# Attention on one core: value products in 64-column halves, probability sums in 32-column quarters, reciprocal on a square tile

### What does this kernel compute?

```python
def one_block(qblk):
    s = jnp.einsum('bqhd,bkhd->bhqk', qblk, k).astype(jnp.float32) * scale
    p = jax.nn.softmax(s, axis=-1).astype(v.dtype)
    return jnp.einsum('bhqk,bkhd->bqhd', p, v)
```

### What does the change do?

The f32 product with 128 stationary columns (64 of values, 64 of ones) and 512 streamed columns is cut up. Values: two products, each with 64 stationary columns and 256 streamed columns, one that writes PSUM partitions 0 to 63 (the first half of the queries) and one that writes 64 to 127 (the second half). Sums: four products, each with 32 stationary columns of ones and 128 streamed columns, to the four quarters of the partitions. They are issued for three key tiles at a time, values first. The order of the turn changes: groups 0, 1 and 2 of the value products stand behind score groups 1, 3 and 5, then come groups 3 and 4, the transposes of the maximum, group 5, and the transposes that spread it. The reciprocal goes from 64 x 512 to 128 x 128, and the one multiply of 64 x 512 becomes eight of 32 x 128.

```diff
--- before.py
+++ after.py
@@ -959,6 +959,7 @@
 
 
     NB, QB = SEQ // 512, 512
+    HB = QB // 2
     BLOCKS = H * NB
     G = 3
     GROUPS = T // G
@@ -974,6 +975,7 @@
         mq = sb("max_cols", [P, 4])
         mrep = mx[:, 1, :].rearrange("p (c n) -> p c n", c=4)
         o_sb = sb("out_T", [64, QB])
+        inv = sb("sums_inverse", [P, P])
         banks = [ctx.enter_context(nc.psum_tensor(f"abank{b}", [P, 512], F32)) for b in range(8)]
         kq_loaded, v_loaded = ParitySignal(nc, ctx, "head_kq_loaded", 3), ParitySignal(nc, ctx, "head_v_loaded")
         ones_set = ctx.enter_context(nc.semaphore("ones_set"))
@@ -1060,26 +1062,39 @@
                     m = pe.transpose(banks[4][:, c * P:(c + 1) * P], mrep[:, c, :], perm["ident"][:, :])
                 m.then_inc(sg["max_psum"].sem, 1)
 
+            def weighted(u, j, b, g):
+                ps, p = banks[5 + j % 2], sc[j % 2]
+                if g == 0:
+                    sg["out"].wait(pe, b - 2)
+                sg["probs"].wait(pe, b, g + 1)
+                for kt in range(g * G, (g + 1) * G):
+                    for half in range(2):
+                        pe.matmul(ps[64 * half:64 * half + 64, 0:HB], v1[u][:, kt, 0:DV], p[:, kt, half * HB:(half + 1) * HB],
+                                  start=(kt == 0), stop=(kt == T - 1), skip_group_check=True)
+                for kt in range(g * G, (g + 1) * G):
+                    for c in range(4):
+                        m = pe.matmul(ps[32 * c:32 * c + 32, HB:HB + P], v1[u][:, kt, DV:DV + 32], p[:, kt, c * P:(c + 1) * P],
+                                      start=False, stop=(kt == T - 1), skip_group_check=True)
+                return m
+
             def turn(pair, j, b, more):
                 nxt = (j + 1) % (2 * NB)
                 u, nu = j // NB % 2, nxt // NB % 2
                 if more and nxt % NB == 0:
                     head_ready(pair * 2 + 1 if nxt == NB else pair * 2 + 2, nu)
-                for kt in range(T):
-                    if more and kt < GROUPS:
-
+                for g in range(GROUPS):
+                    if more:
                         for s in range(G):
-                            score(nu, nxt % NB, b + 1, kt * G + s)
-                    if kt == 0:
-                        sg["out"].wait(pe, b - 2)
-                    if kt % G == 0:
-                        sg["probs"].wait(pe, b, kt // G + 1)
-                    m = pe.matmul(banks[5 + j % 2][:, :], v1[u][:, kt, :], sc[j % 2][:, kt, :], start=(kt == 0), stop=(kt == T - 1))
-                    if more and kt == 11:
-                        max_rows(b + 1)
-                    if more and kt == 14:
-                        max_spread(b + 1)
-                m.then_inc(sg["out_psum"].sem, 1)
+                            score(nu, nxt % NB, b + 1, g * G + s)
+                    if g % 2:
+                        weighted(u, j, b, g // 2)
+                weighted(u, j, b, 3)
+                weighted(u, j, b, 4)
+                if more:
+                    max_rows(b + 1)
+                weighted(u, j, b, 5).then_inc(sg["out_psum"].sem, 1)
+                if more:
+                    max_spread(b + 1)
 
             sg["rounded"].wait(pe, 0)
             sg["rest"].wait(pe, 0)
@@ -1160,9 +1175,14 @@
                 ps = banks[5 + j % 2]
                 sg["out_psum"].wait(dve, b)
                 sg["out_stored"].wait(dve, b - 1)
-                dve.reciprocal(o_sb[:, :], ps[64:128, :]).then_inc(sg["out"].sem, 1)
+                dve.reciprocal(inv[:, :], ps[:, HB:HB + P]).then_inc(sg["out"].sem, 1)
                 sg["out"].wait(dve, b, 1)
-                dve.tensor_tensor(o_sb[:, :], ps[0:64, :], o_sb[:, :], ALU.mult).then_inc(sg["out"].sem, 1)
+                for c in range(4):
+                    for d in (0, 32):
+                        r = 64 * (c // 2) + d
+                        x = dve.tensor_tensor(o_sb[d:d + 32, c * P:(c + 1) * P], ps[r:r + 32, c % 2 * P:(c % 2 + 1) * P],
+                                              inv[32 * c:32 * c + 32, :], ALU.mult)
+                x.then_inc(sg["out"].sem, 1)
 
             def turn(pair, j, b, more):
                 for g in range(2, GROUPS):
```

### What did one profiled run look like?

The page is one execution under the profiler, slowest core; times in us unless marked ns, Lnnn a source line. Parts: engine busy times, 40 slices in busy tenths (PEclk is TensorE's granted clock), DMA queues, the critical chain, the costliest instruction groups (busy, mean ns, idle before and its releaser), DMA issues. The chain is left out here.

```text
span 3360.5 us, 43682 instructions
## 1 busy us (share of the span) xinstructions
PE 3048.0 (91%) x14565; PEld 2160.1 (64%) x14565; DVE 2038.4 (61%) x2743; ACT 1360.2 (40%) x2061; POOL 350.1 (10%) x380
## 2 busy tenths in 40 slices
PE   6799999999888699999999999799399999999992
PEld 1355555555588455555555555588298989999992
DVE  1133333333377589888888888454766766667663
ACT  0133333333222456556656655211244444444442
POOL 0011111111154000000000000122011111111011
PEclk9899999999877799999999999899599999999996
DMA  8511121111221201101101100433366776767666
GB/s 319 156 63 62 65 68 62 62 62 56 89 88 63 56 4 32 33 4 32 33 5 31 32 5 5 150 131 128 123 201 202 212 213 201 215 209 233 203 178 238
DMA packets 254672, 363.14 MB, mean 108 GB/s; under 512 B 36436, under 2 KB 170583, under 8 KB 252888
## 3 DMA queue, kind: packets, MB, share of 16 engines
q1 hardware_dynamic: 245336, 327.97, 30.5%
q0 software_dynamic: 9216, 33.56, 4.5%
HBM read 279.65 MB, written 81.83 MB: 108 GB/s over the span
## 5 line engine op out<-in xcount | busy, mean ns | idle before, releaser
L479 PE MATMUL bank<-w_in_sb,h_T 128*128 128x512 f32 (+1 forms) x1440 | 609.8, 578 | 2.1 <-DVE h_T L628 2.1
L1649 PE MATMUL ebank<-gathered_T,w_gate_up 128*128 128x256 f32 x4608 | 558.3, 283 | 11.5 <-issue 5.4
L1649 PEld LDWEIGHTS ebank<-gathered_T,w_gate_up 128*128 128x128 f32 x4608 | 554.7, 191 | 13.9 <-issue 7.9
L1040 PE MATMUL abank<-head_qT,head_kT 96*128 96x512 f32 x1728 | 503.0, 437 | 58.6 <-DVE head_qT L1130 35.4
L1077 PE MATMUL abank<-scores,head_v 128*128 128x512 f32 x1152 | 540.5, 597 | 2.8 <-ACT scores L1111 2.8
L1040 PEld LDWEIGHTS abank<-head_qT,head_kT 96*128 96x128 f32 x1728 | 332.9, 194 | 221.5 <-issue 82.3
L479 PEld LDWEIGHTS bank<-w_in_sb,h_T 128*128 128x128 f32 x1440 | 270.4, 191 | 299.3 <-issue 299.1
L1111 ACT ACTIVATE scores<-scores 128x1536 f32<-128x1536 f32 x192 | 287.0, 1495 | 350.1 <-DVE scores L1157 350.1
L1157 DVE TENSOR_TENSOR scores<-scores,abank 128x1536 f32<-128x1536 f32 x192 | 324.7, 1743 | 58.9 <-PE abank L1060 58.9
L1105 ACT ACTIVATE scores<-abank 128x512 f32<-128x512 f32 x576 | 317.2, 610 | 45.7 <-PE abank L1040 39.5
L1077 PEld LDWEIGHTS abank<-scores,head_v 128*128 128x128 f32 x1152 | 215.5, 191 | 176.2 <-issue 157.7
(11 more groups left out here) (255 smaller groups left out, 3114.7 us busy)
## 6 DMA issues: line engine op xcount, KB each, us to landing
w_gate_up_whole<-in_w_exp_gate SPq DMA_DIRECT2D x48, 1024.0 KB, 5.5
w_gate_up_whole<-in_w_exp_up SPq DMA_DIRECT2D x48, 1024.0 KB, 8.2
w_down_whole<-in_w_exp_down SPq DMA_DIRECT2D x192, 256.0 KB, 4.2
ada_w<-in_w_ada SPq DMA_DIRECT2D x12, 2048.0 KB
scratch_ret<-ret_rows SPq DMA_DIRECT2D x72, 256.0 KB, 2.5
x_tile<-in_x_all SPq DMA_DIRECT2D x18, 512.0 KB
w_in_sb<-in_w_in SPq DMA_DIRECT2D x4, 2048.0 KB, 18.6
chunk_qk<-scratch_ret SPq DMA_DIRECT2D x16, 512.0 KB
```

What stands on the lines that cost most here:

```text
L479: m = pe.matmul(banks[bank][:, 0:n], hT[u][:, k, :], w_in[:, k, lo:lo + n], start=(k == 0), stop=(k == KD - 1))
L1040: m = pe.matmul(banks[kt % 3][:, :], kT[u][:, kp, k], qT[u][:, qp, q], start=(n == 0), stop=(n == 2))
L1649: x = pe.matmul(banks[f % 3][:, j * CAP:(j + 1) * CAP], w_gu[c][:, wp, j, k, o:o + P], xsT[:, xp, k, :], start=(k == 0 and n == 0), stop=( ...
```

### What were the times without the change?

| what | value |
|---|---|
| time, median of 3 runs | 3365.13 us (3362.68 to 3367.17) |
| span of the profiled execution | 3360.5 us |
| attention, first to last value product | about 1140 to 2111 us of the span |
| TensorE busy over the whole span | 3048.0 us, 91% |
| VectorE busy over the whole span | 2038.4 us, 61% |
| ScalarE busy over the whole span | 1360.2 us, 40% |

### What happened to the run time?

Change in run time: +2.0%.

The changed kernel takes 3429.0 us (median of 4 runs, 3421.93 to 3442.29) against 3366.15 us for the kernel before it: ratio 1.0202, 95% interval 1.0175 to 1.0228. It is 63 us slower.

The account below looks back on a forecast made before the run. Attention was taken as held by TensorE and VectorE at once, VectorE's chain filling the 30.3 us block. Gains of 0.7 and 0.6 us, together 1.3 us a block, 43 us over 32 blocks, gave 3322 us, range 3285 to 3425.

Parts of the forecast that it names:

- VectorE's chain fills the period: Attention: VectorE's serial chain takes the whole 30.3 us block, 25.9 us busy, the rest mostly waits; TensorE is busy 28.9 us.
- the pieces would run side by side: TensorE's value product, 16.9 us a block: halves need 8.4 us, quarters 4.2 us if all four overlap.
- the 4.2 us: TensorE time freed per attention block by overlapping pieces; about half expected to go on many small records and shape changes.
- the 27 us a block: TensorE's expected time per attention block after the change, under VectorE's chain.
- The stronger rival: Value sums: only neighbours overlap, two deep, nothing freed; period near 32 us, 3410 us; no own chance, slower overall 0.40.
- The output step: VectorE, each block: reciprocal falls from 3.36 to about 0.95 us, multiply rises from 0.68 to 2.4 us; net gain 0.7 us.
- The step that failed: VectorE's wait for the second transposes shrinks by about 0.6 us a block, with cheaper key tiles ahead of them.
- changes of shape that cost more: TensorE's array changes shape about 17 times a block; in the rival case each costs about 0.1 us.

### Why the kernel became slower, and where the prediction went wrong

I had forecast a gain of 43 us, from a shorter output step on VectorE and a shorter wait for the second transposes of the maximum, with TensorE's cheaper value products out of the way. The kernel lost 63 us. The forecast was wrong.

The main cause is the place of the transposes of the maximum in TensorE's order. The change moved them one group of three key tiles back: the first set from behind group 3 (key tile 11) to behind group 4, the second from behind group 4 to behind group 5, the last. VectorE, whose serial chain sets the pace, waits for both, and its wait for the first set rose from 1.65 to 2.60 us a block. With the transposes moved forward by one group and all else of the change kept, that wait was 0.75 us a block and the kernel took 3355.9 us instead of 3429.0; with the kernel before and only its transposes moved back by three key tiles it took 3473.4 us instead of 3363.9. The cost of the late place is thus 73 us with the pieces, 80 us with undivided products in threes (3463.2 against 3382.8 us), and 109.5 us with single key tiles. Of the 73 us, the wait for the first set accounts for 59 (2.60 against 0.75 us a block, 32 blocks) and VectorE's wait for scores for 18 (2.12 against 1.55 us a block), by the profiled executions.

From one kernel to the next the loss splits into three terms, 64 us together: value products in threes with the transposes behind groups 3 and 4 cost 18 us (3365.0 to 3382.8 us), of which some may lie behind the attention; the pieces with their output step gain 27 us (3382.8 to 3355.9); the late transposes cost 73 us (3355.9 to 3429.0).

The prediction's steps, one by one:

- That VectorE's chain fills the period and TensorE is just beneath it: borne out. With the transposes forward, an added VectorE operation of 0.74 us a block cost 37.5 us in all, 1.17 us a block.
- That the pieces would run side by side, with about half of the 4.2 us that this frees on TensorE in a block eaten by their overhead: right for the pieces. Three key tiles went from 2.57 us to 2.24 us, 2.0 us a block. TensorE did not come down to the 27 us a block that I had forecast, though: it was busy 29.1 us in the changed kernel, at a granted clock of 0.93, against 28.95 us before at 0.98; with the transposes forward it was 27.7 us, at 0.98. The stronger rival, that neighbours alone overlap and nothing is freed, did not happen: the 24 sum records of a group take 0.79 us from the start of the first to the start of what follows (1617.61 to 1618.40), 33 ns each, while 128 columns at the rate of the undivided record (0.43 us for 512) would be 107 ns. The sums overlap more than three deep, the value pieces 1.8 deep (12 records in 1.45 us, 121 ns each, against 214 ns for 256 columns). With the period near 32 us this rival gave 3410 us, and the period came out at 31.82 us; that is chance, as its cause was another.
- The Trainium skill's page "TensorE: Matmul & The Clock Gate", section "Measured speedup vs the span model", gives 2.38 times for three column tiles at 512 columns; this trace has about 3.2 times for four, so it agrees in kind.
- The output step: forecast to save 0.7 us a block, it saved 0.81 us (reciprocal 3.36 to 0.95 us, multiply 0.68 to 2.28 us). Right. The forecast's own sum was rounded loosely: 0.7 and 0.6 us over 32 blocks are 42 us, not 43.
- The step that failed: that the waits for the transposes would shrink, by 0.6 us a block, because cheaper key tiles stand ahead of the second set. The prediction looked only at the interval from the first set to the second, and that fell by 0.20 us only (3.02 to 2.82 us in the block shown), as did the wait for the second set, by 0.19 us a block. It left out how much TensorE has to do between the last scores and the first set: nine key tiles where seven stood, 6.72 us now against 6.01 us, although each key tile is cheaper. The wait for the first set grew by 0.95 us a block.
- A term that was missing altogether: with the value products in threes the scores of the next block reach VectorE later. Its wait for scores in the maximum rose from 0.52 to 2.12 us a block. It was already 1.97 us with undivided products in threes and forward transposes, so it comes with the grouping. That threes push the score groups apart is my reading of it; no run isolates it.
- The range reached up to 3425 us, but for another reason: little or no gain from the pieces, and changes of shape that cost more. The loss did not come from there, as the pieces gained 27 us.

About TensorE's clock: in attention the mean granted clock fell from 0.98 to 0.93 of 2.4 GHz. It was near half of it (1.2 GHz) behind some idle stretches. In this block of the changed kernel TensorE had stood idle for 5.17 us; the granted clock was then 0.63 and 0.52 in two stretches of 4 us, and 18 score products took 7.42 us, against 4.37 us for the next 18:

```profile
1629.30 7.42 PE L1042 MATMUL abank<-head_qT,head_kT 96*128 96x512 f32 x18 [5.17 <-DVE head_qT L1145]
1638.88 4.37 PE L1042 MATMUL abank<-head_qT,head_kT 96*128 96x512 f32 x18
...
1628.00:1632.00 4.00, 2.71 (x6) 2.15 (x7) 3.88 (x10) 0.60 (x1) 0.00 (x0) 0.63 0.00 0
1632.00:1636.00 4.00, 4.00 (x11) 3.12 (x10) 3.96 (x5) 3.05 (x4) 0.00 (x0) 0.52 0.15 33
```

I had taken the clock for more than half of the loss. With added products in the idle stretches the clock was 0.98 again, and the kernel took 3429.95 us against 3429.0 us. So filling the idle time wins nothing; as the added products take TensorE's time themselves (busy 904.78 against 859.03 us in 940 us), what the lower clock alone costs stays open. Whatever it costs is contained in the 73 us of the late transposes, as the clock is 0.98 with them forward. The Trainium skill's page "TensorE: Matmul & The Clock Gate", section "Why this matters for your kernels", advises against idle gaps between bursts for the clock's sake; the fall of the clock behind idle time agrees with that.

What stays open: 16.2 us of the 64.5 us of span lie behind the attention, in a part whose code the change doesn't touch. In the profile of the kernel before, TensorE stops twice among its expert products for 9.9 us in all (5.4 and 4.4 us), in the changed one six times for 21.8 us, stops of over 3 us counted. The kernel with undivided products in threes and forward transposes stops there for 19.5 us, so neither the pieces nor the late transposes are needed for it. It hides a part of what the better order is worth: with pieces and forward transposes the router stage was reached 14.2 us earlier than in the kernel before (2163.7 against 2178.0 us), and the part behind it took 15.2 us longer (1197.8 against 1182.6 us). The packets on the queue that loads instructions rose from 77 to 157 over the span, but with undivided products in threes they were only 95; no run isolates the reason.

### What carries over to other kernels?

When two engines hand work to each other and one of them runs a serial chain, count for each handover what the other engine has queued ahead of it, before and after, not only how much its work shrinks: one group of 2.24 us a block in the wrong place cost 73 us here. With the transposes forward, 2.0 us a block saved on TensorE bought nothing that could be seen: with VectorE's step made about as long as before, the kernel with pieces took 3393.4 us, the one with undivided products 3382.8 us. With the transposes late, the pieces did shorten the wait, from 3.46 to 2.60 us a block (3463.2 and 3429.0 us). When a product is regrouped for the array's sake, move small operations that another engine waits for forward, and keep a group behind them as work for the wait. The change is worth keeping with the transposes one group earlier, 3355.9 us, 0.3% under the kernel before.

### What did the hardware show that I had not expected?

- Four 32-column f32 pieces overlap more than three deep, even though each product is two records on the same columns of the array: 33 ns a record, against 27 ns worked out at full overlap.
- Changing between the full array, halves and quarters costs little: a group of 1.28 us of values (12 x 107 ns) and 0.64 us of sums (24 x 27 ns), worked out at full overlap from the undivided rate, took 2.24 us, so an estimated 0.32 us for two changes of shape and all else. The Trainium skill's page "TensorEngine Tiling (Array Packing)", section "Key Properties", says that a change of mode drains the engine; the 0.39 us pause of weight loads ahead of each group of sums would fit it, but no run isolates a change of mode.
- Eight multiplies of 32 x 128 took 285 ns each, 2.28 us, 3.3 times the one of 64 x 512 (0.68 us) for the same elements.
- Products added in TensorE's idle time raised the granted clock from 0.93 to 0.98 over the attention, and the time stayed at 3430 us: what the clock gave back and what the added products took cannot be told apart here.
